# Gating each expert's rows as they are stored, instead of after they are summed: GpSimd multiplies and stores, VectorE places the rows in the fourth round

### What is the reference?

```python
probs = softmax(hf @ w_router)
vals, idx = top_k(probs, 2)
wts = vals / sum(vals)                       # two weights a token
combine = sum(one_hot(idx, 8) * wts)         # 256 x 8
y = 0
for e in range(8):
    gate_e, up_e = split(hf @ w_gu[e], 2)
    y = y + combine[:, e:e+1] * ((silu(gate_e) * up_e) @ w_down[e])
x = x + gate * y                             # gate: one row of 1024, from the conditioning vector
out = x * rsqrt(mean(x * x)) * final_norm
```

### Which lines change?

1. In each round ScalarE only copies PSUM to `ysb` (`take_rows`, which signals `y_sb`); it no longer waits for its writes and issues no store. GpSimd waits for `y_sb`, multiplies `ysb` in place by the gate row (128x1024), waits for its own writes, and issues the store from its own DMA queue (`keep_rows`). That stands behind the gather of the next round's rows and ahead of `h_lo`.
2. After the last round VectorE multiplies PSUM banks 4 and 5 by the gate row into `ysb` (two instructions of 128x512); ScalarE waits for that and issues the last store. ScalarE's two copies there go.
3. The multiplication by the gate row after the sum (L3194, three instructions) goes.
4. `place_rows` moves from the end to the start of round `moe3` on VectorE.

```diff
-    "dve": {..., "moe3": 7, ...},   "dve_end": {"end": 22},
+    "dve": {..., "moe3": 24, ...},  "dve_end": {"end": 2},
@@ GpSimd
+            def keep_rows(block):
+                pool.wait_ge(*e.at("y_sb", 1))
+                g.tensor_tensor(ysb[:], ysb[:], gate[2][:], ALU.mult).then_inc(*e.inc("y_gated"))
+                pool.wait_ge(*e.at("y_gated", 1))
+                g.dma_start(y_rows[block], ysb[:]).then_inc(*e.inc("saved", 16))
+
             for j, p in enumerate(EXPERTS):
                 e.enter(p)
                 if j >= 1:
                     pool.wait_ge(*e.at("x_turned", 0))
                 g.indirect_dma_start(xt[:], None, x_rows, ...).then_inc(*e.inc("x_in_rows", 16))
+                keep_rows(j)
                 for i in range(2):
                     pool.wait_ge(*e.at("x_hi", i + 1))
                     ...
@@ the round "more", on GpSimd
                     g.indirect_dma_start(xt[:], None, x_rows, ...).then_inc(*e.inc("x_in_rows", 16))
+                    keep_rows(NEXP + j)
                     pool.wait_ge(*e.at("saved", 1, 16))
@@ ScalarE
-            def keep_rows(block, name="y_sb"):
+            def take_rows():
                 for c in range(2):
                     ins = a.activation(ysb[:, c * 512:(c + 1) * 512], PS[:, 4 + c, :], ACT.Copy)
-                ins.then_inc(*e.inc(name))
-                act.wait_ge(*e.last(name))
-                return act.dma_start(y_rows[block], ysb[:])
+                ins.then_inc(*e.inc("y_sb"))
...
                     if s == 0:
                         act.wait_ge(*e.at("split_used", 0))
-                        keep_rows(block).then_inc(*e.inc("saved", 16))
+                        take_rows()
...
-                act.wait_ge(*e.at("downs_done", 1))
-                keep_rows(count + NEXP, "y_sb_last").then_inc(*e.inc("saved_last", 16))
+                act.wait_ge(*e.at("y_sb_last", 1))
+                act.dma_start(y_rows[count + NEXP], ysb[:]).then_inc(*e.inc("saved_last", 16))
@@ VectorE
                 for p in EXPERTS[1:]:
                     start(p)
+                    if p == "moe3":
+                        place_rows()
                     expert()
...
             e.enter("end")
-            place_rows()
             dve.wait_ge(*e.at("bank3", 0))
+            dve.wait_ge(*e.at("downs_done", 1))
+            for c in range(2):
+                half = slice(c * 512, (c + 1) * 512)
+                ins = v.tensor_tensor(ysb[:, half], PS[:, 4 + c, :], gate[2][:, half], ALU.mult)
+            ins.then_inc(*e.inc("y_sb_last"))
             for m in range(MT):
                 ...
                 for cols in (slice(0, D),) if m == 0 else (slice(0, 512), slice(512, D)):
-                    link(v.tensor_tensor(ya[:, m, cols], ya[:, m, cols], gate[2][:, cols], ALU.mult))
                     v.tensor_tensor(x[:, m, cols], x[:, m, cols], ya[:, m, cols], ALU.add).then_inc(*e.inc("x_last"))
```

More of the change, by code:

```diff
@@ L282 @@
     "downs_done": {"end": 1},
-    "dve": {"pre": 26, "lay0": 94, "lay1": 82, "na": 47, "ffn": 101, "mla": 29, "rt": 10, "go": 23, "moe0": 11, "moe1": 7, "moe2": 7, "moe3": 7, "moe4": 7, "moe5": 7, "moe6": 7, "moe7": 7, "more": 7},
-    "dve_end": {"end": 22},
+    "dve": {"pre": 26, "lay0": 94, "lay1": 82, "na": 47, "ffn": 101, "mla": 29, "rt": 10, "go": 23, "moe0": 11, "moe1": 7, "moe2": 7, "moe3": 24, "moe4": 7, "moe5": 7, "moe6": 7, "moe7": 7, "more": 7},
+    "dve_end": {"end": 2},
     "final": {"end": 3},
@@ L319 @@
     "router": {"mla": 1, "rt": 1},
-    "row_of": {"end": 1},
-    "row_w": {"end": 1},
+    "row_of": {"moe3": 1},
+    "row_w": {"moe3": 1},
+    "y_gated": {"moe": 1, "more": 1},
     "rows_set": {"mla": 3},
@@ L888, in _ @@
                                          ).then_inc(*e.inc("x_in_rows", 16))
+                    keep_rows(NEXP + j)
                     pool.wait_ge(*e.at("saved", 1, 16))
             e.enter("end")
-            pool.wait_ge(*e.at("row_of", 1))
+            pool.wait_ge(*e.at("row_of", 0))
             pool.wait_ge(*e.at("saved_last", 1, 16))
@@ L1860, in x_hi, with expert @@
                                  ACT.Copy).then_inc(*e.inc("x_hi"))
-            def keep_rows(block, name="y_sb"):
+            def take_rows():
                 for c in range(2):
                     ins = a.activation(ysb[:, c * 512:(c + 1) * 512], PS[:, 4 + c, :], ACT.Copy)
-                ins.then_inc(*e.inc(name))
-                act.wait_ge(*e.last(name))
-                return act.dma_start(y_rows[block], ysb[:])
-            def expert(block):
+                ins.then_inc(*e.inc("y_sb"))
+            def expert():
                 def act_hi(s):
@@ L1911, in experts @@
                 e.resume("moe0")
-                expert(0)
-                for i, p in enumerate(EXPERTS[1:]):
+                expert()
+                for p in EXPERTS[1:]:
                     e.enter(p)
                     done[0] = 0
-                    expert(1 + i)
+                    expert()
                 act.wait_ge(*e.at("rows_set", 0, 16))
@@ L1923, in experts @@
                     with act.If(count > rep):
-                        expert(rep + NEXP)
+                        expert()
                 e.enter("end")
-                act.wait_ge(*e.at("downs_done", 1))
-                keep_rows(count + NEXP, "y_sb_last").then_inc(*e.inc("saved_last", 16))
+                act.wait_ge(*e.at("y_sb_last", 1))
+                act.dma_start(y_rows[count + NEXP], ysb[:]).then_inc(*e.inc("saved_last", 16))
                 for m in range(MT):
-                    act.wait_ge(*e.at("row_w", 1))
+                    act.wait_ge(*e.at("row_w", 0))
                     act.wait_ge(*e.at(f"y_row{m}", 1, 16))
@@ L2573, in expert, with place_rows @@
                 act_lo(MOE_SLOTS - 1)
+            def place_rows():
+                full, ahead = rw[:, 256:264], rw[:, 264:272]
+                r3 = lambda a: rows[:, a:a + 16].rearrange("p (m x) -> p m x", m=MT)
+                base, extra, late, at_, pick = rows[:, 64:72], rows[:, 72:80], r3(0), r3(16), r3(32)
+                chosen3 = rw[:, 240:256].rearrange("p (m x) -> p m x", m=MT)
+                over8 = lambda a: a.unsqueeze(1).broadcast_to([P, MT, NEXP])
+                link(v.tensor_scalar(base, row_no[:, 0:NEXP], float(P), float(P), ALU.mult, ALU.add))
+                link(v.scalar_tensor_tensor(out=extra, in0=ahead, scalar=float(P), in1=base,
+                                            op0=ALU.mult, op1=ALU.subtract))
+                link(v.tensor_scalar(extra, extra, float(P * NEXP), None, ALU.add))
+                link(v.tensor_scalar(late, rank[:], P - 0.5, None, ALU.is_gt))
+                link(v.tensor_tensor(late, late, over8(extra), ALU.mult))
+                link(v.tensor_tensor(at_, rank[:], over8(base), ALU.add))
+                link(v.tensor_tensor(at_, at_, late, ALU.add))
+                link(v.tensor_tensor(at_, at_, chosen3, ALU.mult))
+                first, second = rows[:, 48:50], rows[:, 50:52]
+                link(v.tensor_reduce(second, at_, AX_X, ALU.max))
+                link(v.tensor_scalar(late, chosen3, -1e5, 1e5, ALU.mult, ALU.add))
+                link(v.tensor_tensor(late, late, at_, ALU.add))
+                link(v.tensor_reduce(first, late, AX_X, ALU.min))
+                v.tensor_copy(row_of[:], rows[:, 48:52]).then_inc(*e.inc("row_of"))
+                for i, r in enumerate((first, second)):
+                    link(v.tensor_tensor(pick, at_, r.unsqueeze(2).broadcast_to([P, MT, NEXP]), ALU.is_equal))
+                    link(v.tensor_tensor(pick, pick, wcol[:], ALU.mult))
+                    ins = v.tensor_reduce(rows[:, 80 + 2 * i:82 + 2 * i], pick, AX_X, ALU.add)
+                    if i == 0:
+                        link(ins)
+                ins.then_inc(*e.inc("row_w"))
+                dve.wait_ge(*e.last("row_w"))
             def experts():
@@ L2629, in experts @@
                         dve.sem_inc(settled)
[L2631 to L2660, removed]
             e.enter("pre")
```

### Where does the old version spend its time?

The page is one execution under the profiler, slowest core; times in us unless marked ns, Lnnn a source line. Parts: engine busy times, 40 slices in busy tenths (PEclk is TensorE's granted clock), DMA queues, the critical chain, the costliest instruction groups (busy, mean ns, idle before and its releaser), DMA issues.

```text
span 1493.5 us, 20600 instructions
## 1 busy us (share of the span) xinstructions
PE 1385.5 (93%) x7688; PEld 1164.8 (78%) x7688; DVE 1215.9 (81%) x1479; ACT 865.8 (58%) x1222; POOL 109.9 (7%) x116
## 2 busy tenths in 40 slices
PE   3999999999989899999998899999999999999992
PEld 2878778887778777998886787888888888888781
DVE  7979758697686647989877538999999999999995
ACT  2535545455454545344345646788787888787771
POOL 1000000000010000000000005011011011010101
PEclk9989999999999999999999999999999999999996
DMA  9946625476265714778783118999999999997872
GB/s 398 362 170 253 250 99 187 166 268 240 106 240 233 267 57 170 282 284 325 297 345 124 57 77 334 356 385 377 384 391 374 385 377 382 395 373 299 331 289 99
DMA packets 61551, 402.73 MB, mean 270 GB/s; under 512 B 6535, under 2 KB 9735, under 8 KB 15117
## 3 DMA queue, kind: packets, MB, share of 16 engines
q1 hardware_dynamic: 52560, 379.45, 65.4%
q10 hardware_dynamic: 7020, 15.17, 2.8%
q0 software_dynamic: 1872, 6.82, 1.3%
HBM read 392.49 MB, written 8.91 MB: 269 GB/s over the span
## 4 chain that ended last, share of the span: by engine, by line
PE 63%; DVE 23%; ACT 7%; DMA 3%; issue 3%; POOL 0%; ACTq 0%; DVEq 0%; POOLq 0%; SPq 0%
PE PS L911 17%; PE PS L913 17%; PE PS L912 17%; DVE w_lo L2371 10%; DVE acc L2394 3%; DMA raw<-in_ws 3%; ACT w_hi L1744 2%; PE PS L1082 1%; PE PS L1102 1%; DVE h_lo L2435 1%; PE PS L992 1%; PE PS L1091 1%; PE PS L1402 1%; PE PS L1032 1%; PE PS L923 1%
## 5 line engine op out<-in xcount | busy, mean ns | idle before, releaser
L2371 DVE TENSOR_TENSOR w_lo<-raw,w_hi 128x2048 fp32r<-128x2048 f32 x231 | 534.4, 2313 | 38.8 <-ACT w_hi L1744 29.5
L1744 ACT ACTIVATE w_hi<-raw 128x2048 fp32r<-128x2048 f32 x231 | 438.1, 1915 | 131.5 <-DMA raw<-in_ws 81.1
L911 PE MATMUL PS<-w_hi,h_hi 128*128 128x512 f32 (+2 forms) x812 | 331.3, 408 | 9.5 <-DVE w_lo L2371 3.3
L913 PE MATMUL PS<-w_hi,h_lo 128*128 128x512 f32 (+2 forms) x812 | 315.5, 389 | 0.0
L912 PE MATMUL PS<-w_lo,h_hi 128*128 128x512 f32 (+2 forms) x684 | 264.6, 387 | 0.0
L911 PE MATMUL PS<-h_hi,w_hi 128*128 128x256 f32 x776 | 228.2, 294 | 4.4 <-DVE h_lo L2435 1.3
L913 PE MATMUL PS<-h_hi,w_lo 128*128 128x256 f32 x776 | 219.8, 283 | 0.0
L912 PE MATMUL PS<-h_lo,w_hi 128*128 128x256 f32 x776 | 219.7, 283 | 0.0
L2394 DVE SCALAR_TENSOR_TENSOR acc<-raw,cs,acc 128x512 f32<-128x512 f32 x252 | 189.5, 752 | 8.9
L911 PEld LDWEIGHTS PS<-w_hi,h_hi 128*128 128x128 f32 x812 | 153.6, 189 | 48.9 <-issue 7.5
L913 PEld LDWEIGHTS PS<-w_hi,h_lo 128*128 128x128 f32 x812 | 153.3, 189 | 31.7
(11 more groups left out here) (342 smaller groups left out, 1865.2 us busy)
## 6 DMA issues: line engine op xcount, KB each, us to landing
raw<-in_ws SPq DMA_DIRECT2D x303, 1024.0 KB, 6.3
raw_rows<-in_ws SPq DMA_DIRECT2D x28, 1024.0 KB, 6.0
raw_gates<-in_ws SPq DMA_DIRECT2D x28, 1024.0 KB, 6.5
y_rows<-ysb ACTq DMA_DIRECT2D x10, 512.0 KB, 7.7
rp<-in_rp ACTq DMA_DIRECT2D x8, 384.0 KB, 5.4
ckb<-in_ck ACTq DMA_DIRECT2D x2, 1024.0 KB, 7.6
y_rows<-ones ACTq DMA_DIRECT2D x3, 512.0 KB, 5.1
x<-in_x SPq DMA_DIRECT2D x1, 1024.0 KB, 13.3
```

Of the source, the lines that this page charges most:

```text
L911: t.matmul(out, lhs[0], rhs[0], start=start, stop=False, skip_group_check=True)
L913: return t.matmul(out, lhs[1], rhs[0], start=False, stop=stop, skip_group_check=True)
L1744: a.activation(wh[:, SPL_AT[e.phase][i], :], raws[r], ACT.Copy).then_inc(*e.inc("hi"))
L2371: v.tensor_tensor(wls[r], raws[r], wh[:, s, :].bitcast(F32), ALU.subtract).then_inc(*e.inc("raw_used"))
```

### How long did it take before?

| what | us |
|---|---|
| median of 3 runs | 1497.46 |
| lowest and highest run | 1490.18, 1500.74 |
| the profiled execution | 1495.59 |
| its span, first to last instruction | 1493.5 |
| TensorE (PE) busy | 1385.5 (93%) |
| VectorE (DVE) busy | 1215.9 (81%) |
| ScalarE (ACT) busy | 865.8 (58%) |
| GpSimd (POOL) busy | 109.9 (7%) |
| HBM read and written | 392.49 MB and 8.91 MB, 269 GB/s over the span |

### Did it help?

The edit cost 1.3% of the run time.

The changed kernel takes 1512.99 us (median of 4 runs, 1512.49 to 1514.52) against 1494.49 us of the kernel before on the same chip (4 runs): ratio 1.0127, 95% interval 1.0104 to 1.0149, so slower. The forecast was 1513. Its profiled execution took 1512.49 us, span 1510.7: 17.2 us above the span before, where 17.3 were predicted (18.5 us by the medians).

A forecast was written before the change was run, and what follows sets the result against it. TensorE and VectorE were both taken as full, VectorE with about one us of rest a round. 13.2 + 2.1 + 3.7 - 1.7 = 17.3 us on 1495.59 gave 1512.9, forecast 1513, range 1503 to 1520.

The forecast's parts named there:

- multiplication, `moe1` to `moe7`: In these seven rounds, GpSimd's multiplication delays VectorE and through it TensorE: 13.2 us more in all.
- `more`: In the round after moe7, VectorE ends last to the end, so nearly all the delay counts: 2.1 us more (0 to 2.4).
- The multiplication excludes w_lo: Behind ScalarE's copy each round, GpSimd's multiplication keeps VectorE out about 2.2 us; one w_lo takes about 4.5 us.
- 1.88 us a round: TensorE's loss in moe1 to moe7: 1.23 us at the turn behind a_lo, about 0.65 more through h_lo late in the round.
- The request one w_lo later: Rival: GpSimd's multiplication gets in a w_lo later, partly beside the two hb; 0.94 us a round, 1505.4 us; chance 0.20.
- Not slower: Rival: GpSimd's multiplication only takes gaps, VectorE loses 0.05 us each time; 1497 us in all; chance 0.06.
- moe0 and the store cost nothing: In moe0 GpSimd multiplies while VectorE waits for tanh and runs the hb; the store from GpSimd's queue adds nothing.
- place_rows, 3.7 us: At the start of moe3, place_rows delays VectorE's first w_lo and TensorE waits: 3.7 us more (3.0 to 3.8).
- The end, 1.7 us gained: After TensorE's last product: 2.25 us from three removed multiplications, less 0.34 and 0.2 given back; 1.7 gained (1.0 to 2.2).

The follow-up runs named there:

- a_place_end: The changed kernel with place_rows back at the end, behind VectorE's two multiplications out of PSUM: 1507.73 us, ratio 1.0076 to the kernel before.
- a_late: The changed kernel with place_rows at the end and GpSimd waiting for the round's fourth w_lo before it multiplies: 1500.05 us, ratio 1.0041.
- a_no_mul: The changed kernel without GpSimd's multiplication by the gate row, its store kept in GpSimd's queue: 1495.45 us, ratio 1.0006 to the kernel before.
- a_memset: The changed kernel with two GpSimd instructions that only write ysb in place of the multiplication: 1497.69 us, ratio 1.0017 to the kernel before.
- a_two_mul: The changed kernel with GpSimd's multiplication made twice: 1523.12 us, ratio 1.0169 to the kernel before.
- b_no_gate: The kernel before without the three multiplications by the gate row at the end, nothing else changed: one run, 1490.62 us.

### Why was the prediction right, and where it was not?

| term | predicted | measured |
|---|---|---|
| ahead of the rounds | 0 | +1.1 |
| `moe0` | 0 | 0.0 |
| multiplication, `moe1` to `moe7` | +13.2 | +10.7 (`a_place_end`) |
| `more` | +2.1 | +2.0 |
| `place_rows` | +3.7 | +3.8 (against `a_place_end`) |
| the end | -1.7 | -0.4 |
| sum | +17.3 | +17.2 |

Two terms were mis-sized with opposite signs (2.5 us too much, 1.3 too much gained), and 1.1 us came from code that is the same in both kernels; that the sum came to 0.1 us is in part luck.

- *The multiplication excludes w_lo.* Right: 4.38 us where 4.5 was said, in each round behind the copy; taken away, made write-only or moved beside PSUM reads, the cost goes. "Not slower", by which GpSimd only takes gaps, falls.
- *1.88 us a round.* Mis-sized: 1.52. The turn behind the copy came 1.12 us later in `moe4` (1.23 said). The step that failed is the second part: `h_lo` was to lose 0.65 us more, and cost 0.48 there (0.4 on the average of the rounds). I had GpSimd's pair move as one block; in the trace a `w_lo` gets in between, and the hold grows only from 0.97 to 1.32.
- *The request one w_lo later.* Not what the changed kernel does, but `a_late` made that case: 0.92 us a round where the rival's price was 0.94.
- *moe0 and the store cost nothing.* Right: 62.83 against 62.82 us, and rounds of 60.5 to 60.6 in `a_no_mul`.
- *place_rows, 3.7 us.* Right in place, and in size partly by luck: the prediction had nothing for the clock, and in this execution it stayed up. In the three other kernels with `place_rows` there, TensorE's clock fell to 1.2 GHz behind the same 3 us of rest, and `moe2` and `moe3` grew by 4.8 us (`a_no_mul`, `a_memset`) and 4.4 (`a_two_mul`, against its own middle rounds), outside the bounds of 3.0 to 3.8.
- *The end, 1.7 us gained.* The step that failed. What was removed gave 2.0 (2.25 said). What was added costs 1.6 in this run where 0.54 was counted: against `b_no_gate`, issue and landing of the last store put the first gather 5.71 us behind TensorE's last product in place of 4.73, and the second sum, which waits for the fourth gather, starts at 15.80 us in place of 14.16. Over the nine kernels with this end and a whole store the end takes 24.8 to 25.8 us, with the first gather at 5.40 to 5.71 and the second sum at 14.8 to 15.8, so 0.4 to 1.4 gained. I had counted the instructions on the engines and not the transfer behind them.

### What carries over to other kernels?

An engine that looks idle can still hold a full one up: ask whether its instruction reads SBUF beside one of the full engine that has two inputs there, and price it by the stretch that they share, not by its length. Cut such work into pieces and give each a place beside instructions of the full engine that read PSUM; here the same work then cost nothing, and older work of the same kind is worth the same search. Work that is hidden at the end of a kernel is not free in a stretch that has no rest.

### What did the hardware show that was not expected?

The granted clock fell in one execution and not in another behind the same idle time. In `a_no_mul` TensorE rested 3.00 us and then ran at 1.2 GHz for 3.4 us, 1.7 us lost; in `a_memset` and `a_two_mul` it rested 3.00 and the clock fell too. In the changed kernel it rested 2.99, after an earlier rest of 0.70, and the next matmuls took 0.39 us. The earlier rest doesn't tell them apart, as `a_two_mul` had one of 0.67. Two rows of TensorE's timelines, `a_memset` and `a_two_mul`:

```profile
1100.63 0.63 PE L922 MATMUL PS<-w_hi,h_hi 128*128 128x512 f32 x1
```

```profile
1112.81 0.63 PE L924 MATMUL PS<-w_hi,h_lo 128*128 128x512 f32 x1
```

In `moe0` two kernels with the same instructions there part in the same way, in the timelines of TensorE behind 128x2 matmuls: first `a_place_end`, then the changed kernel. That is 64.11 against 62.83 us for the round. In seven of the thirteen profiled executions the clock fell in `moe0`. What decides it wasn't tried.

```profile
939.77 0.63 PE L922 MATMUL PS<-w_lo,a_hi 128*128 128x512 f32 x1
```

```profile
942.93 0.39 PE L922 MATMUL PS<-w_lo,a_hi 128*128 128x512 f32 x1
```

At the end of the changed kernel even a 128x1 operation of the norm on GpSimd, with one SBUF input, waits for VectorE. It asks 0.20 us after VectorE's scaling, which has two, has begun, and ends 0.06 us after that has ended: 1.14 us in its timeline. The next one, with VectorE at rest, takes 0.27 us.

```profile
1503.42 1.28 DVE L3214 SCALAR_TENSOR_TENSOR xn_f<-x,st,fnorm 128x1024 f32<-128x1024 f32 x1
1503.62 1.14 POOL L795 TENSOR_SCALAR st<-st 128x1 f32<-128x1 f32 x1 [0.52 <-ACT xn_f L1775]
...
1505.08 0.27 POOL L815 TENSOR_SCALAR st<-st 128x1 f32<-128x1 f32 x1 [0.32 <-POOL st L795]
```
